# Attention matmuls of 32 weight columns, with both heads of a pair taken together

**Trace summary.** One profiled execution on the slowest core, in us unless ns is written; L12 is line 12 of the kernel. 1 busy time (PEld: TensorE's weight loads), 2 busy tenths in 40 slices (PEclk: granted clock), 3 DMA queues, 4 the chain that ended last, 5 costly groups with the idle time before them and its releaser, 6 DMA issues.

```text
span 1645.1 us, 27085 instructions; the slowest of 8 cores (1635.6 to 1645.1 us)
## 1 busy us (share of the span) xinstructions
PE 1544.0 (94%) x8224; PEld 701.9 (43%) x8224; DVE 926.3 (56%) x1238; ACT 1418.8 (86%) x1728; POOL 233.9 (14%) x195
## 2 busy tenths in 40 slices
PE   3889999999997999999999999999999999999995
PEld 1334444444433444444444444444444444444441
DVE  6768878877868642223662212565222386656547
ACT  3588888888775999999899999999999988999992
POOL 2134454444663000000000000000000000000000
PEclk9999999999997999999999999999999999999997
DMA  7963334334206211221102222111121102333334
GB/s 183 198 200 97 122 125 151 104 110 139 68 31 155 93 32 61 95 80 43 46 24 86 72 77 71 33 39 52 58 96 58 39 20 76 135 124 125 132 116 154
DMA packets 41690, 153.05 MB, mean 93 GB/s; under 512 B 5328, under 2 KB 5968, under 8 KB 39120
## 3 DMA queue, kind: packets, MB, share of 16 engines
q1 hardware_dynamic: 40544, 143.85, 27.0%
q0 software_dynamic: 1008, 7.47, 2.8%
HBM read 105.82 MB, written 52.95 MB: 97 GB/s over the span
## 4 chain that ended last, share of the span: by engine, by line
PE 85%; DVE 5%; DMA 4%; issue 3%; ACT 1%; SPq 0%; DVEq 0%; POOL 0%; ACTq 0%; POOLq 0%
PE psx L1052 28%; PE psx L1075 27%; PE psx L912 13%; PE psx L1033 6%; DMA xt<-xt 2%; PE psx L973 2%; PE psx L983 2%; PE psx L925 2%; PE psx L962 1%; PE psx L942 1%; DMA tab_spill<-sin 1%; DVE rc L1448 1%; DMA wq<-wq 1%; PE psx L1022 1%; PE psx L936 1%
## 5 line engine op out<-in xcount | busy, mean ns | idle before, releaser
L1195 ACT ACTIVATE pt<-psx 128x1024 bf16<-128x1024 f32 (+1 forms) x1088 | 1034.8, 997 | 62.6 <-PE psx L1052 43.1
L1052 PE MATMUL psx<-qr,kt 128*128 128x512 bf16 (+3 forms) x2304 | 650.5, 362 | 10.1 <-ACT pt L1195 2.6
L1075 PE MATMUL psx<-pt,vp 128*128 128x512 bf16 (+3 forms) x2304 | 634.6, 362 | 6.1 <-DVE ya L1441 5.8
L1052 PEld LDWEIGHTS psx<-qr,kt 128*128 128x128 bf16 x2304 | 202.1, 97 | 278.2 <-issue 192.7
L1075 PEld LDWEIGHTS psx<-pt,vp 128*128 128x128 bf16 x2304 | 219.5, 98 | 236.8 <-issue 9.8
L1401 DVE TENSOR_TENSOR rr<-psx,xo 128x512 f32<-128x512 f32 x128 | 87.9, 690 | 392.1 <-PE psx L1033 391.5
L1542 POOL TENSOR_TENSOR ps<-px,eb 128x512 bf16<-128x512 f32 x128 | 170.1, 1348 | 180.6 <-ACT px L1165 153.6
L1033 PE MATMUL psx<-wo,g 128*128 128x512 bf16 x512 | 189.7, 384 | 5.2 <-DVE g L1428 2.6
L912 PE MATMUL psx<-ho,w3g 128*128 128x512 bf16 x512 | 120.7, 380 | 2.0 <-DVE qst L1327 1.9
L1448 DVE RECIPROCAL rc<-rc 128x256 f32<-128x256 f32 x64 | 111.7, 1746 | 1.5
L1440 DVE COPY rc<-psx 64x512 f32<-64x512 f32 x64 | 44.1, 688 | 75.4 <-PE psx L1075 73.9
(11 more groups left out here) (129 smaller groups left out, 1391.0 us busy)
## 6 DMA issues: line engine op xcount, KB each, us to landing
xt<-xt SPq DMA_DIRECT2D x15, 2048.0 KB, 9.6
xo<-x_own SPq DMA_DIRECT2D x32, 512.0 KB, 4.4
r_spill<-rr SPq DMA_DIRECT2D x32, 512.0 KB, 2.9
xo<-r_spill SPq DMA_DIRECT2D x32, 512.0 KB, 4.0
out<-ob SPq DMA_DIRECT2D x32, 512.0 KB, 2.7
q_spill<-qst SPq DMA_DIRECT2D x32, 256.0 KB, 3.5
g_spill<-sg SPq DMA_DIRECT2D x16, 512.0 KB, 4.1
qr<-q_spill SPq DMA_DIRECT2D x32, 256.0 KB, 3.4
```

The costliest lines, as they stand in the source:

```text
L1052: m = e.matmul(PSX[k % 2][:, o:o + 512 - c0], lhsT=KT[hh][:, kb * 128:(kb + 1) * 128], rhs=QR[m_ % 4][:, hh, c0:512], start=True, stop=not ...
L1075: m = e.matmul(acc[:, c0:512], lhsT=VP[:, kb, hh:hh + 2, :], rhs=PT[k % 3][:, t, at:at + 512 - c0], start=(s == 0 and n == 0), stop=(s == ...
L1195: e.activation(out=PT[k % 3][:, :, 0:w], in_=PSX[k % 2][:].rearrange("p (a b) -> p a b", a=2)[:, :, 0:w], func=AF.Exp).then_inc(s_exp, 1)
```

**Starting point.**

| what | value |
|---|---|
| time, median of 3 (lowest to highest) | 1670.23 us (1643.4 to 1816.09) |
| profiled execution, its time / its span | 1646.64 / 1645.1 us |
| TensorE busy | 1544.0 us (94%), 8224 matmuls |
| ScalarE busy | 1418.8 us (86%) |
| VectorE busy | 926.3 us (56%) |
| GpSimd busy | 233.9 us (14%) |
| chain that ended last, TensorE's share | 85% (scores 28%, value products 27%) |
| granted TensorE clock, mean of each core | 0.979 to 0.983 |

**Reference program.**

```python
kv = (rmsnorm(kv_lat, kv_a_norm) @ w_kv_b).reshape(B, S, MLA_HEADS, MLA_NOPE + MLA_V)
k_nope, v = kv[..., :MLA_NOPE], kv[..., MLA_NOPE:]
...
s = (einsum('bqhd,bkhd->bhqk', qn, k_nope) + einsum('bqhr,bkr->bhqk', qp, k_pe)) * scale
s = where(key <= query, s, -inf)
p = softmax(s, axis=-1)
o = einsum('bhqk,bkhd->bqhd', p, v)          # 64 value columns a head
...
y = concat([o_a, o_b]) * silu(gate)
x = rmsnorm(x + y @ w_out)
```

**Change tried.** All matmuls of the attention loop, fillers too, are cut into groups of four with 32 weight columns each, which write 32 rows of the output each. The two heads of a pair now step together, slot by slot. For the two slots of a step, `products` puts the values of both heads (two halves of 32 columns each) into bank 4, and `sums` puts row sums of 32 equal rows into bank 5: rows 0 to 63 hold the sums over the first half of the keys, rows 64 to 127 over the second half. GpSimd joins the halves (VectorE does for the last chunk). Five buffers hold exponentials in place of three, the copies of values and sums are doubled, and the columns of the gate and of the output weights are reordered on the host to the new layout.

```diff
-        PT = [SB("pt%d" % i, [128, 2, 512], BF16, pt_off + 2048 * i) for i in range(3)]
+        PT = [SB("pt%d" % i, [128, 2, 512], BF16, pt_off + 2048 * i if i < 4 else pt4_off) for i in range(5)]
 ...
-        slots = [(p, j, hh, s) for p, j in chunks for hh in range(2) for s in range(4 * j + 3)]
+        slots = [(p, j, hh, s) for p, j in chunks for s in range(4 * j + 3) for hh in range(2)]
 ...
-            return sum(4 * (0.4167 * (512 - c0) + 2.5) + (56.0 if diag else 0.0) for _, c0, _ in pieces)
+            return sum(3.5 * (0.4167 * (512 - c0) + 2.5) + (80.0 if diag else 0.0) for _, c0, _ in pieces)
 ...
-                    m = e.matmul(b, lhsT=WKV[:, 128 * p:128 * p + 128], rhs=KVN[:, t * 512:(t + 1) * 512], start=True, stop=True)
+                    for c in range(4):
+                        w0 = 128 * p + 32 * c
+                        m = e.matmul(b[32 * c:32 * c + 32, :], lhsT=WKV[:, w0:w0 + 32], rhs=KVN[:, t * 512:(t + 1) * 512], start=True, stop=True)
                 elif en[0] == "v":
                     p, t = en[1], en[2]
                     for w in range(4):
-                        c0 = t * 512 + w * 128
-                        m = e.matmul(b[:, w * 128:(w + 1) * 128], lhsT=KVN[:, c0:c0 + 128], rhs=WKV[:, 512 + 128 * p:512 + 128 * p + 128],
-                                     start=True, stop=True)
+                        for c in range(4):
+                            c0 = t * 512 + w * 128 + 32 * c
+                            m = e.matmul(b[32 * c:32 * c + 32, w * 128:(w + 1) * 128], lhsT=KVN[:, c0:c0 + 32], rhs=WKV[:, 512 + 128 * p:512 + 128 * p + 128],
+                                         start=True, stop=True)
 ...
-                    m = e.matmul(b, lhsT=G[g % 4][:, pc, i * 128:(i + 1) * 128], rhs=WO[:, kc, hf * 512:(hf + 1) * 512], start=(pc == 0), stop=(pc == 3))
+                    for c in range(4):
+                        c0 = i * 128 + 32 * c
+                        m = e.matmul(b[32 * c:32 * c + 32, :], lhsT=G[g % 4][:, pc, c0:c0 + 32], rhs=WO[:, kc, hf * 512:(hf + 1) * 512], start=(pc == 0), stop=(pc == 3))
 ...
-                        m = e.matmul(PSX[k % 2][:, o:o + 512 - c0], lhsT=KT[hh][:, kb * 128:(kb + 1) * 128], rhs=QR[m_ % 4][:, hh, c0:512],
-                                     start=True, stop=not (diag and t == 0))
+                        for c in range(4):
+                            rows, k0 = slice(32 * c, 32 * c + 32), kb * 128 + 32 * c
+                            m = e.matmul(PSX[hh][rows, o:o + 512 - c0], lhsT=KT[hh][:, k0:k0 + 32], rhs=QR[m_ % 4][:, hh, c0:512],
+                                         start=True, stop=not (diag and t == 0))
                         if diag and t == 0:
-                            m = e.matmul(PSX[k % 2][:, o:o + 128], lhsT=IDN[:], rhs=NEGT[:], start=False, stop=True)
+                            for c in range(4):
+                                rows, w = slice(32 * c, 32 * c + 32), 32 * c + 32
+                                m = e.matmul(PSX[hh][rows, o:o + w], lhsT=IDN[:, rows], rhs=NEGT[:, 0:w], start=False, stop=True)
                 m.then_inc(s_qk, 1)
+            def products(d):
+                p, j, _, s = slots[2 * d]
+                m_ = cidx[(p, j)]
+                pieces, _ = slot_pieces(2 * d)
+                if s == 0 and m_ == 0:
+                    for b in (4, 5):
+                        q.wait_ge(s_free[b], uses[b])
+                if s == 0 and m_ >= 1:
+                    q.wait_ge(s_af, 2 * m_ - 1)
+                q.wait_ge(s_vp1, 2)
+                q.wait_ge(s_exp, 2 * d + 2)
+                last = s == last_slot(j)
+                for n, t in enumerate((1, 0)):
+                    for i, (kbs, c0, at) in enumerate(pieces):
+                        for c in range(4):
+                            hh, half = c % 2, c // 2
+                            m = e.matmul(bank(4)[32 * c:32 * c + 32, c0:512], lhsT=VP[:, kbs[t], 2 * hh, 32 * half:32 * half + 32],
+                                         rhs=PT[(2 * d + hh) % 5][:, t, at:at + 512 - c0], start=(s == 0 and n == 0), stop=(last and n == 1 and i == len(pieces) - 1))
+                m.then_inc(s_pv, 1)
+            def sums(d):
+                p, j, _, s = slots[2 * d]
+                m_ = cidx[(p, j)]
+                pieces, _ = slot_pieces(2 * d)
+                last = s == last_slot(j)
+                if s == 0 and m_ >= 1:
+                    q.wait_ge(s_af, 2 * m_)
+                for i, (kbs, c0, at) in enumerate(pieces):
+                    for c in range(4):
+                        hh, t = c % 2, c // 2
+                        m = e.matmul(bank(5)[32 * c:32 * c + 32, c0:512], lhsT=VP[:, kbs[t], 1, 0:32],
+                                     rhs=PT[(2 * d + hh) % 5][:, t, at:at + 512 - c0], start=(s == 0), stop=(last and i == len(pieces) - 1))
+                m.then_inc(s_pv, 1)
 
             scores(0)
             scores(1)
-            for k in range(NS):
-                p, j, hh, s = slots[k]
-                if k + 2 < NS:
-                    scores(k + 2)
-                a = cidx[(p, j)] * 2 + hh
-                pieces, diag = slot_pieces(k)
-                acc = bank(4 + a % 2)
-                if s == 0 and a < 2:
-                    q.wait_ge(s_free[4 + a], uses[4 + a])
-                if s == 0 and a >= 2:
-                    q.wait_ge(s_af, a - 1)
-                q.wait_ge(s_vp1, 2)
-                q.wait_ge(s_exp, k + 1)
-                todo = [(kbs[t], c0, at, t) for t in (1, 0) for kbs, c0, at in pieces]
-                for n, (kb, c0, at, t) in enumerate(todo):
-                    m = e.matmul(acc[:, c0:512], lhsT=VP[:, kb, hh:hh + 2, :], rhs=PT[k % 3][:, t, at:at + 512 - c0], start=(s == 0 and n == 0),
-                                 stop=(s == last_slot(j) and n == len(todo) - 1))
-                m.then_inc(s_pv, 1)
-                for en in fill[k]:
+            scores(2)
+            for d in range(NS // 2):
+                if 2 * d + 3 < NS:
+                    scores(2 * d + 3)
+                products(d)
+                if 2 * d + 4 < NS:
+                    scores(2 * d + 4)
+                sums(d)
+                for en in fill[2 * d] + fill[2 * d + 1]:
                     filler(en)
 ...
-                if k >= 3:
-                    q.wait_ge(s_pv, k - 2)
                 q.wait_ge(s_qk, k + 1)
-                e.activation(out=PT[k % 3][:, :, 0:w], in_=PSX[k % 2][:].rearrange("p (a b) -> p a b", a=2)[:, :, 0:w], func=AF.Exp).then_inc(s_exp, 1)
+                if k == 4:
+                    wait_q_stored(q, 4 * NSL)
+                e.activation(out=PT[k % 5][:, :, 0:w], in_=PSX[k % 2][:].rearrange("p (a b) -> p a b", a=2)[:, :, 0:w], func=AF.Exp).then_inc(s_exp, 1)
 ...
-            def read_acc(k):
-                p, j, hh, s = slots[k]
-                a = cidx[(p, j)] * 2 + hh
-                acc = bank(4 + a % 2)
-                vr = slice(64 * hh, 64 * hh + 64)
-                sr = slice(64 - 64 * hh, 128 - 64 * hh)
-                q.wait_ge(s_pv, k + 1)
-                q.wait_ge(s_yn, 4 * (a // 2))
-                e.tensor_copy(out=RC[vr, :], in_=acc[sr, :])
-                e.tensor_copy(out=YA[vr, :], in_=acc[vr, :]).then_inc(s_af, 1)
+            def read_acc(m, d):
+                q.wait_ge(s_pv, 2 * d + 1)
+                if m >= 2:
+                    q.wait_ge(s_yn, 4 * (m - 1))
+                e.tensor_copy(out=YA[m % 2][:], in_=bank(4)).then_inc(s_af, 1)
+                q.wait_ge(s_pv, 2 * d + 2)
+                if m < 4 * NSL - 1:
+                    e.tensor_copy(out=RC[m % 2][:], in_=bank(5)).then_inc(s_af, 1)
+                else:
+                    q.wait_ge(s_sm, 3 * m)
+                    e.tensor_copy(out=SWP[:], in_=bank(5)[64:128, :]).then_inc(s_sm, 1)
+                    q.wait_ge(s_sm, 3 * m + 1)
+                    for r in (0, 64):
+                        e.tensor_tensor(out=RC[m % 2][r:r + 64, :], in0=bank(5)[0:64, :], in1=SWP[:], op=ALU.add).then_inc(s_sm, 1)
 
             def norm_half(m, n):
 
                 p, j = chunks[m]
                 cl = slice(256 * n, 256 * n + 256)
-                q.wait_ge(s_af, 2 * m + 2)
-                e.reciprocal(out=RC[:, cl], in_=RC[:, cl]).then_inc(s_yn, 1)
+                q.wait_ge(s_af, 2 * m + 1)
+                q.wait_ge(s_sm, 3 * m + 3)
+                R = RC[m % 2]
+                e.reciprocal(out=R[:, cl], in_=R[:, cl]).then_inc(s_yn, 1)
                 q.wait_ge(s_yn, 4 * m + 2 * n + 1)
-                e.tensor_tensor(out=YT[:, p, j * 512 + 256 * n:j * 512 + 256 * n + 256], in0=YA[:, cl], in1=RC[:, cl], op=ALU.mult).then_inc(s_yn, 1)
+                e.tensor_tensor(out=YT[:, p, j * 512 + 256 * n:j * 512 + 256 * n + 256], in0=YA[m % 2][:, cl], in1=R[:, cl], op=ALU.mult).then_inc(s_yn, 1)
 ...
+            for m in range(4 * NSL - 1):
+                R = RC[m % 2]
+                q.wait_ge(s_af, 2 * m + 2)
+                if m:
```

(62 more changed lines are left out.)

**Forecast.** ScalarE's exponentials were to set the end, with the gain bounded by their 62.6 us of idle time: 1646.6 us, less 47 us of idle, plus 2 us for the last norm, gives about 1602 us, range 1588 to 1655.

**Outcome.** Change in run time: -1.3%.

The changed kernel takes 1622.3 us (median of 4, 1621.1 to 1623.9). Against the kernel before the ratio is 0.9869, with a 95% interval of 0.9855 to 0.9882: faster by 1.3%, some 22 us, about half of what was forecast. Two of the four runs of the kernel before (1670.2 and 1816.1 us) fell in a slower state of the chip and are left out of the ratio, which goes by the other two, 1643.4 and 1644.4 us.

A forecast was written before the change was run, and what follows sets the result against it.

The forecast's parts named there:

- this step of the forecast: Attention loop: TensorE leads by a little; packing values and sums apart makes three streams of 512 columns from four, 0.215 us each.
- four narrow matmuls run side by side: Attention loop on TensorE: if four 32-column matmuls overlap, 7 streams per pair replace 8, 1.51 us for 1.73.
- The fear that they would run one after another: Attention loop: narrow matmuls don't overlap, loop 3.2 ms, about 3700 us in all; slower by over 2% had chance 0.18.
- ScalarE would set the end, with TensorE at ease: Attention loop, per pair: TensorE needs 1.76 us with fillers against 1.99 us for two exponentials, so TensorE has slack.
- the idle time taken off, 47 us of 62.6: Idle before exponentials in the attention loop: 47 us of 62.6 us goes; chunk changes keep some.
- the bound that the forecast took it for: Attention loop: the gain cannot exceed the 62.6 us that exponentials lose idle before them.
- over three times as many instructions cost nothing: TensorE in the attention loop: at about 55 ns per load and matmul, 34 per pair take 1.9 us, under two exponentials.
- The part after the last exponential's start: End of the kernel: the longer last norm adds 2 us.
- the accumulators that both heads now share: Chunk changes in the attention loop: heads sharing one accumulator pair wait for VectorE's copy, keeping some of the idle time.

**Why the forecast had the direction right and the size wrong.**

The forecast was about 1602 us from 1646.6 us, a gain of some 45 us; measured were 1622.3 us and a gain of some 22 us.

**The main cause of the gain is the one stream of eight that TensorE no longer runs per pair of slots.** A stream is a pass of 512 columns through TensorE, and a pair of slots is one step over the keys for each of two heads. With that stream put back into the changed kernel, by making row sums twice, it took 1676.7 us: 54 us more, and slower than the kernel before, so the rest of the change gains nothing in sum. With a quarter of the value matmuls left out of the kernel before instead, all of them in one half of its loop, that took 1619.8 us, some 26 us less. So this step of the forecast was right: 64 columns of ones beside 64 of values were a stream too many, and TensorE led.

**That four narrow matmuls run side by side was right.** Eight of them take 0.61 us on the timeline, and the next group starts 0.42 to 0.43 us after; two wide ones took 0.59 us and 0.43 us. The Trainium skill, "TensorEngine Tiling (Array Packing)", section "Key Properties", says that different tiles can execute in parallel, and these rows agree. The fear that they would run one after another did not come true.

**That ScalarE would set the end, with TensorE at ease, was wrong.** The forecast compared 1.76 us of TensorE's work per pair with 1.99 us for two exponentials and took the difference for slack. But scores have two banks, and a bank goes round: exponential 1.02 us, 0.14 us until the next scores start in it, 0.73 us until the next exponential starts. That is 1.89 us, with TensorE's score matmuls inside it. Two exponentials would need 1.84 us (they start 0.92 us apart when nothing holds them), not 1.99 us: that figure is two durations, and the durations overlap. So in about half of its full pairs of slots (the median is 1.89 us) the loop changed from TensorE's throughput to this latency; other pairs take longer. The two runs that each took another two streams from TensorE show it: left out of value products and sums, behind the scores, they brought the time to 1595.8 us, with scores still 1.89 us apart per bank; left out of the scores, inside the round, to 1555.6 us, with exponentials 0.91 us apart. Work of the same size, an estimated 234 us (two streams of 0.215 us in 544 pairs), was worth 26.5 us in one place and 66.6 us in the other. The Trainium skill, "TensorEngine Tiling (Array Packing)", section "PSUM Bottleneck", warns that copying out of PSUM, where matmuls leave their results, may become the bottleneck once tiling has made TensorE faster. Here it was not the reader's own speed, but the way round the banks between reader and writer.

**The term that was mis-sized is the idle time taken off, 47 us of 62.6.** In its place the loop lost 26.1 us between its first and last exponential: 10.7 us of idle time before exponentials (62.6 to 51.9) and 14.8 us of their busy time, as they moved closer together. Nor was the idle time the bound that the forecast took it for: with half of the score matmuls left out the busy time of exponentials fell too, to 979.5 us, and the kernel took 1555.6 us, almost 90 us less than the kernel before. What stands between the loop and ScalarE's own pace can be sized from the starts of the exponentials. The round stands 0.05 us over ScalarE's own 1.84 us, an estimated 22 us over the 447 full pairs of slots. Beyond 1.89 us each, those pairs take another 39 us in sum: two banks leave little head start, so that a delay of TensorE soon reaches ScalarE (a stop of 2.99 us, below, was followed by a wait of 4.07 us there). With two more streams taken away behind the scores, that second part fell to 21 us and the idle time to 32.4 us. "Released by score matmuls" was thus read as a lack of TensorE time alone, and part of it is the round: in and right behind half-width slots ScalarE stood idle for 25 us in the changed kernel, and 16 us of that stayed with those two streams gone.

**That over three times as many instructions cost nothing was wrong.** The forecast took their rate, 55 ns for a load and a matmul, as the only limit. The kernel before with nothing changed but the loop's matmuls cut into four took 1673.3 us, ratio 1.0149 (1.0043 to 1.0256), some 25 to 29 us more, and TensorE stood still for 15.6 us with no other cause than the issue. In the changed kernel such waits are 9.6 us (4.5, 2.6, 1.8 and 0.7 us by line). The longest, near the start of the loop, has its idle time in brackets on TensorE's timeline, and so has ScalarE's wait behind it:

```profile
526.70 0.61 PE L1062 MATMUL psx<-qr,kt 128*32 128x512 bf16 x8
530.31 1.05 PE L1088 MATMUL psx<-pt,vp 128*32 128x512 bf16 x8 [2.99 <-issue]
```

```profile
532.51 1.02 ACT L1235 ACTIVATE pt<-psx 128x1024 bf16<-128x1024 f32 x1 [4.07 <-PE psx L1062]
```

From 526 to 532 us two of the DMA queues did this (packets, MB, share of the DMA engines' time):

```profile
q0 software_dynamic: 58, 0.95, 82.4%
...
q8 instruction: 1, 0.02, 1.0%
```

In TensorE's pause the trace has a packet of the instruction queue in flight, from 528.00 to 528.93 us, and TensorE goes on 1.38 us after its end. All eight stops over 0.5 us in the changed kernel end 1.27 to 1.51 us after such a packet has ended, while packets come some 6.6 us apart in the loop: TensorE was waiting for instructions. That the data queue beside it made this packet late is likely, but not shown. The instruction queue moved 3.08 MB in all, before 1.20 MB. The Trainium skill, "Runtime: NRT & Kernel Launch", section "Instruction fetch mechanics", says that instructions come in blocks of 16 KiB, 256 of them, and that crossing to the next is mostly hidden. Here 9.6 us of such waits over 188 packets agree with "mostly", and they are not nothing. Where the rest of the 25 to 29 us comes from, beside the 15.6 us of such waits, no run separates. Nor does any run set wide against narrow matmuls with seven streams and all else alike, so how much of the missing gain is the price of narrow matmuls stays open.

**Right were two smaller terms.** The part after the last exponential's start grew by 2.3 us, forecast 2. And the accumulators that both heads now share cost nothing more: TensorE waited 4.5 us for VectorE's copy of them, before 5.8 us.

**What to carry to other kernels.**

Before counting a faster producer as slack, add up one round of the buffer between producer and consumer, with both of the latencies, and compare it with the consumer's own time: here, with two buffers, a full pair of slots stayed at that round of 1.89 us (the median) until work was taken out of it, and idle time put down to the producer may be latency. Take the consumer's time from the spacing of its starts, not from its durations. Then ask where the removed work stood, since work inside the round was worth two and a half times as much here as work beside it. And price more instructions by a run that only splits them: here the split alone cost 25 to 29 us with eight streams, where the saved stream was worth 54 us. When a run leaves work out to size a saving, see that it is left out evenly: a quarter of the value matmuls, all in one half of the loop, left the other half at its old pace.

**What the runs showed of the hardware.**

- Changing between matmuls of 128 and of 32 weight columns costs TensorE 0.10 to 0.12 us each time (0.53 us from a wide pair to narrow matmuls in place of 0.43 us, 0.33 us from four narrow ones to a wide one in place of 0.21 us). Code with wide scores and narrow value products (1742.7 us) was slower than all-narrow code (1622.3 us) by 120 us. The Trainium skill, "TensorEngine Tiling (Array Packing)", section "Key Properties", says that a change of tiling mode drains the engine, and these 0.10 to 0.12 us agree.
- TensorE can wait for its own instructions in straight code: up to 3.0 us at once in the changed kernel and 3.6 us in the kernel before with its matmuls cut into four. The seventeen stops of 0.5 us or more in these two ended 1.27 to 1.57 us after an instruction packet had ended.
- An exponential that reads one half of a bank twice lasted longer, 1082 ns in the mean in place of 997, while the spacing of starts stayed at 0.91 us: the duration of one ScalarE instruction is not the rate at which they go.
